# Gated linear attention: block-wide gate sums by scan, factors applied to the projections in PSUM

### Which function is being tuned?

```python
log_a = log_sigmoid(gg @ w_gla_gate + b_gla_gate) / 16        # per token, 4 heads x 64
b = cumsum(log_a, within a chunk)                             # b_ref: middle of the chunk, b_last: its end
att     = (q * exp(b - b_ref)) @ (k * exp(b_ref - b)).T       # causal, inside the chunk
o_intra = att @ v
kv      = (k * exp(b_last - b)).T @ v
S       = exp(b_last) * S + kv                                # state, from chunk to chunk
o       = o_intra + (q * exp(b)) @ S_before                   # then rmsnorm, times silu(gr)
```

### Which lines change?

The gate projection and its logarithm move into the front and are done once for the 512 tokens of a block, with the gate's columns on the partitions and tokens along the free axis. Two scans on VectorE build the running sums; a scan's multiplier is 0 at the first token of each chunk and 1 elsewhere. Two subtractions form the differences to the middle and the end of each chunk, five activations form the factors. VectorE multiplies the projections of q and k with the factors as it takes them out of PSUM. The second projection of k is left out; TensorE transposes the factored k instead. In the ticks the steps 0, 1 and 2 of a chunk are gone and the others have new places. The softmax bound (bnd, bb) moves to later places in the front. New buffers lie in the MLP's arena, which is free in the front, and the staging of the prologue's modulation weights moves with it. The diff, cut to its core:

```diff
-GLA_STEPS = ((0, 0), (1, 2), (2, 4), (3, 5), (5, 5), (4, 7), (9, 7), (6, 7), (8, 8), (7, 10))
+GLA_STEPS = ((3, 0), (5, 0), (4, 2), (9, 2), (6, 2), (8, 3), (7, 5))
...
         if here:
+            s = self.wslot(("in", 1536, 16))
+            self.group("gg", n, 0, s)
             self.take(("qn", n), "A")
             add(("qn", n))
...
+                    if ch == 0 and tt == 0 and here:
+                        self.gz(n)
                     if ch == 0 and tt in (1, 3) and here:
+                        add(("gz2" if tt == 1 else "gz3", n))
+                    if ch and tt in (1, 3) and here:
                         add(("bnd" if tt == 1 else "bnd8", n))
-                    if ch and tt == 1 and here:
-                        self.take(("bb", n), "A")
-                        add(("bb", n))
...
             for i in range(4):
                 self.group("gr", n, i, sr)
                 self.group("gv", n, i, sv)
+                if i < 2 and not prev:
+                    add(("gz2" if i == 0 else "gz3", n))
+                if i == 2:
+                    self.take(("bb", n), "A")
+                    add(("bb", n))
             s = self.wslot(("in", 0, 512))
             for i in range(4):
                 self.group("qk", n, i, s)
             if prev:
                 self.tp(f, 1, 0, None)
-            for i in range(4):
-                self.group("kt", n, i, s)
-            if prev:
                 self.tp(f, 1, 1, None)
-            s = self.wslot(("in", 1536, 16))
-            self.group("gg", n, 0, s)
+            for hb in range(2):
+                self.take(("kct", n, hb), "A")
+            add(("kct", n))
         else:
             for half in range(2):
                 self.tp(f, 1, half, None)
+
+    def gz(self, n):
+        for blk in range(2):
+            self.take(("gz", n, blk), "A")
+        self.items.append(("gz", n))
...
-    gqT = R[:, 0, :].rearrange("p (k t) -> p k t", t=TB)
-    gkT = R[:, 1, :].rearrange("p (k t) -> p k t", t=TB)
-    gktok = R[:, 2, :].rearrange("p (a n) -> p a n", n=256)
+    kA = R[:, 2, 0:512].bitcast(BF16).rearrange("p (k t) -> p k t", t=TB)
+    kC = R[:, 2, 512:1024].bitcast(BF16).rearrange("p (a n) -> p a n", n=256)
...
+    gsp = arena[:, 2048:3072]
+    kCT = arena[:, 2048:2560].bitcast(BF16).rearrange("p (k t) -> p k t", t=TB)
+    cum = arena[:, 3072:4096]
+    eA, eK, eB, eC = [arena[:, i * 1024:(i + 1) * 1024] for i in range(4, 8)]
...
-                    if step == 0:
+                    if step == 3:
+                        k = begin(e, ("ba", c))
                         if tt == 0:
-                            e.wait_ge(wg_in, 32)
-                            freed(e, ("gg", g, 0))
-                        k = begin(e, ("bz", c))
-                        e.matmul(ps[k][:, 0:256], lhsT=ggT[0:17, csl], rhs=wg[0:17, :], start=True, stop=True).then_inc(full[k], 1)
-                    elif step == 1:
-                        k = begin(e, ("bc", c))
-                        e.wait_ge(lg_s, c + 1)
-                        e.matmul(ps[k][:, 0:256], lhsT=cf[:, 384:512], rhs=Lg[:], start=True, stop=True).then_inc(full[k], 1)
-                        k = begin(e, ("bt", c))
-                        for blk in range(2):
-                            mm = e.matmul(ps[k][:, blk * 128:(blk + 1) * 128], lhsT=Lg[:, blk * 128:(blk + 1) * 128], rhs=cf[:, 256:384], start=True, stop=True)
-                        mm.then_inc(full[k], 1)
-                    elif step == 3:
-                        k = begin(e, ("ba", c))
-                        e.wait_ge(gla_p, 6 * c + 6)
+                            freed(e, ("qk", g, 3))
                         for h in range(4):
-                            mm = e.matmul(ps[k][:, h * 128:(h + 1) * 128], lhsT=kA[:, h // 2, :], rhs=qAz[h % 2][:, h // 2, :], start=True, stop=True)
+                            mm = e.matmul(ps[k][:, h * 128:(h + 1) * 128], lhsT=kA[:, h // 2, csl], rhs=qAz[h % 2][:, h // 2, csl], start=True, stop=True)
...
+                elif kind == "gz":
+                    g = it[1]
+                    e.wait_ge(wg_in, 32)
+                    freed(e, ("gg", g, 0))
+                    for blk in range(2):
+                        k = begin(e, ("gz", g, blk))
+                        e.matmul(ps[k][:, :], lhsT=wg[0:17, blk * 128:(blk + 1) * 128], rhs=ggT[0:17, :], start=True, stop=True).then_inc(full[k], 1)
+                elif kind == "kct":
+                    g = it[1]
+                    freed(e, ("qk", g, 3))
+                    for hb in range(2):
+                        k = begin(e, ("kct", g, hb))
+                        for i in range(4):
+                            tt, blk = 2 * hb + i // 2, i % 2
+                            mm = e.matmul(ps[k][:, i * 128:(i + 1) * 128], lhsT=kCT[:, blk, tt * 128:(tt + 1) * 128], rhs=ident_b, start=True, stop=True)
                         mm.then_inc(full[k], 1)
...
-                elif kind == "qk" and it[2] < 2:
-                    _, g, i, _s = it
-                    if i == 0 and g:
+                elif kind == "gz":
+                    g = it[1]
+                    if g > 1:
+                        ready(e, ("f2", g - 2, 1, 3))
+                    else:
+                        ready(e, ("am", 11 if g else 3))
+                    for blk in range(2):
+                        k = ready(e, ("gz", g, blk))
+                        e.activation(out=gsp[:, blk * 512:(blk + 1) * 512], in_=ps[k][:, :], func=AF.Exp, scale=-1.0).then_inc(free[k], 1)
+                    freed(e, ("gz", g, 0))
+                    freed(e, ("gz", g, 1))
+                    e.activation(out=gsp, in_=gsp, func=AF.Ln, bias=1.0, scale=1.0).then_inc(lg_s, 1)
+                elif kind == "gz3":
+                    g = it[1]
+                    e.wait_ge(cum_s, 4 * g + 4)
+                    if g:
+                        freed(e, ("bkv", 4 * g - 1))
+                    e.activation(out=dec[:], in_=cum.rearrange("p (k c t) -> p k c t", k=2, t=128)[:, :, :, 127], func=AF.Exp, scale=-1.0 / 16.0)
+                    e.activation(out=eA, in_=gsp, func=AF.Exp, scale=-1.0 / 16.0)
+                    e.activation(out=eB, in_=cum, func=AF.Exp, scale=-1.0 / 16.0)
+                    e.activation(out=eK, in_=gsp, func=AF.Exp, scale=1.0 / 16.0)
+                    e.activation(out=eC, in_=eC, func=AF.Exp, scale=1.0 / 16.0).then_inc(ge_s, 1)
+                elif kind == "kct":
+                    g = it[1]
+                    if g:
                         e.wait_ge(x1_done, 8 * g)
-                    elif i == 0:
+                    else:
                         e.wait_ge(xs_done[0], 4)
-                    k = ready(e, ("qk", g, i))
-                    e.activation(out=gqT[:, i, :], in_=ps[k][:, :], func=AF.Identity, scale=0.125).then_inc(free[k], 1)
-                elif kind == "kt":
-                    _, g, tt, _s = it
-                    k = ready(e, ("kt", g, tt))
-                    e.activation(out=gktok[:, tt, :], in_=ps[k][:, 0:256], func=AF.Copy).then_inc(free[k], 1)
+                    for hb in range(2):
+                        k = ready(e, ("kct", g, hb))
+                        e.activation(out=kC[:, 2 * hb:2 * hb + 2, :], in_=ps[k][:, :].rearrange("p (a n) -> p a n", n=256), func=AF.Copy).then_inc(free[k], 1)
...
-                    if step == 0:
-                        k = ready(e, ("bz", c))
-                        e.activation(out=Lg[:], in_=ps[k][:, 0:256], func=AF.Exp, scale=-1.0).then_inc(free[k], 1)
-                        freed(e, ("bz", c))
-                        e.activation(out=Lg[:], in_=Lg[:], func=AF.Ln, bias=1.0, scale=1.0).then_inc(lg_s, 1)
-                    elif step == 1:
-                        k = ready(e, ("bt", c))
-                        bT3 = ps[k][:, 0:256].rearrange("p (k t) -> p k t", t=128)
-                        e.wait_ge(dv_b, 2 * c + 2)
-                        if c:
-                            freed(e, ("bkv", c - 1))
-                            e.wait_ge(gla_p, 6 * c)
-                        e.activation(out=dec[:], in_=bT3[:, :, 127], func=AF.Exp)
-                        for blk in range(2):
-                            e.activation(out=eA[:, blk, :], in_=bT3[:, blk, :], func=AF.Exp, bias=nbrf[:, blk:blk + 1], scale=1.0)
-                            e.activation(out=eK[:, blk, :], in_=bT3[:, blk, :], func=AF.Exp, bias=brf[:, blk:blk + 1], scale=-1.0)
-                        e.activation(out=eB[:], in_=bT3, func=AF.Exp).then_inc(free[k], 1)
-                        k = ready(e, ("bc", c))
-                        e.activation(out=eC[:], in_=ps[k][:, 0:256], func=AF.Exp).then_inc(free[k], 1)
-                    elif step == 9:
+                    if step == 9:
...
+            e.memset(scan1[:], 1.0).then_inc(ones_s, 1)
+            e.wait_ge(ones_s, 1)
+            e.memset(A(scan1, 0, [[512, 128], [128, 4]]), 0.0)
...
-                elif kind == "qk" and it[2] >= 2:
```

(113 more changed lines are left out.)

### What did one profiled run look like?

The page is one execution under the profiler, slowest core; times in us unless marked ns, Lnnn a source line. Parts: engine busy times, 40 slices in busy tenths (PEclk is TensorE's granted clock), DMA queues, the critical chain, the costliest instruction groups (busy, mean ns, idle before and its releaser), DMA issues.

```text
span 4304.5 us, 68365 instructions; the slowest of 8 cores (4285.9 to 4304.5 us)
## 1 busy us (share of the span) xinstructions
PE 3856.2 (90%) x19926; PEld 1680.2 (39%) x19926; DVE 1963.3 (46%) x4418; ACT 2016.9 (47%) x4422; POOL 29.4 (1%) x48
## 2 busy tenths in 40 slices
PE   4666999999999999999999989999998989999988
PEld 1222444343344434334343434344343434434334
DVE  1232455464355545454364546444354645444342
ACT  1232544546543454636544453645644453655631
POOL 1000000000000000000000000000000000000000
PEclk9877999999999999999999999999999999999999
DMA  9997344342354535252353534243343535244234
GB/s 172 161 179 173 99 128 147 102 146 87 109 157 137 148 122 153 83 173 89 99 166 119 167 109 157 89 160 97 105 157 121 158 98 178 87 126 140 79 127 137
DMA packets 486913, 563.85 MB, mean 131 GB/s; under 512 B 29231, under 2 KB 448255, under 8 KB 486564
## 3 DMA queue, kind: packets, MB, share of 16 engines
q1 hardware_dynamic: 458052, 533.43, 40.4%
q0 software_dynamic: 28512, 26.04, 5.6%
HBM read 548.76 MB, written 61.90 MB: 142 GB/s over the span
## 4 chain that ended last, share of the span: by engine, by line
PE 74%; ACT 7%; DVE 7%; issue 6%; DMA 5%; SPq 1%; DVEq 0%; ACTq 0%
PE ps L762 24%; PE ps L799 18%; PE ps L770 9%; PE ps L918 6%; PE ps L789 4%; PE ps L897 4%; DMA s_arena<-w_ada 3%; ACT s_Pt L1104 2%; PE ps L722 2%; PE ps L906 2%; ACT s_arena L1118 1%; ACT s_on L1083 1%; PE ps L818 1%; PE ps L749 1%; DMA toep<-s_x 1%
## 5 line engine op out<-in xcount | busy, mean ns | idle before, releaser
L762 PE MATMUL ps<-s_hT,s_wslot 128*128 128x512 bf16 x5632 | 1320.2, 386 | 38.1 <-ACT s_hT L988 24.9
L1104 ACT ACTIVATE s_Pt<-ps,s_nbias 128x512 bf16<-128x512 f32 (+3 forms) x1280 | 730.9, 625 | 476.4 <-PE ps L897 235.9
L799 PE MATMUL ps<-s_wslot,s_arena 128*128 128x512 bf16 x4096 | 933.0, 379 | 0.0
L762 PEld LDWEIGHTS ps<-s_hT,s_wslot 128*128 128x128 bf16 x5632 | 541.8, 99 | 674.4 <-issue 85.9
L1375 DVE TENSOR_TENSOR s_arena<-s_arena 128x512 bf16<-128x512 bf16 x512 | 217.1, 424 | 834.5 <-ACT s_arena L1118 833.1
L799 PEld LDWEIGHTS ps<-s_wslot,s_arena 128*128 128x128 bf16 x4096 | 397.8, 98 | 458.6 <-issue 0.2
L1118 ACT ACTIVATE s_arena<-ps 128x512 bf16<-128x512 f32 x512 | 306.7, 600 | 451.0 <-PE ps L762 449.5
L770 PE MATMUL ps<-s_wslot,s_hT 128*128 128x512 bf16 (+1 forms) x2048 | 400.0, 355 | 18.0 <-DMA s_wslot<-wb_in 18.0
L918 PE MATMUL ps<-s_Pt,s_Vint 128*128 128x512 bf16 (+3 forms) x1280 | 348.9, 354 | 7.5 <-ACT s_den L1114 4.0
L969 ACT ACTIVATE s_arena<-s_x 128x1024 bf16<-128x1024 f32 x128 | 135.3, 1057 | 461.6 <-DVE s_x L1280 246.5
L897 PE MATMUL ps<-s_Qt,s_Kt 64*128 64x512 bf16 (+3 forms) x1280 | 249.2, 356 | 44.4 <-ACT s_Pt L1104 41.0
(11 more groups left out here) (158 smaller groups left out, 3244.8 us busy)
## 6 DMA issues: line engine op xcount, KB each, us to landing
s_wslot<-wb SPq DMA_DIRECT2D x256, 1024.0 KB, 5.6
s_wslot<-wb_in SPq DMA_DIRECT2D x96, 1024.0 KB, 5.8
s_R<-x SPq DMA_DIRECT2D x128, 512.0 KB, 9.7
s_wslot<-wb_out SPq DMA_DIRECT2D x32, 1024.0 KB, 8.5
out<-s_x SPq DMA_DIRECT2D x64, 512.0 KB, 4.6
s_arena<-w_ada SPq DMA_DIRECT2D x12, 2048.0 KB, 29.6
wb<-w_ff POOLq DMA_DIRECT2D x16, 1024.0 KB, 98.1
wb_in<-w_in POOLq DMA_DIRECT2D x6, 1024.0 KB, 65.9
```

Of the source, the lines that this page charges most:

```text
L762: mm = e.matmul(ps[k][:, :], lhsT=wv(sl)[:, kc, c0:c0 + 128], rhs=hT[w][:, kc, :], start=(kc == 0), stop=(kc == 7))
L799: mm = e.matmul(ps[k][:, :], lhsT=uT[:, fc, tt * 128:(tt + 1) * 128], rhs=wv(sl)[:, fl, :], start=(fc == 0), stop=(fc == 31), skip_group_c ...
L1104: e.activation(out=Pt[:, (2 * st + par) % NPT, lo:TB], in_=ps[k][:, lo:TB], func=AF.Exp, bias=nbias[:, h:h + 1], scale=1.0).then_inc(free[ ...
```

### How long did it take before?

| what | value |
|---|---|
| time, median of 3 runs | 4305.5 us (4302.02 to 4570.18) |
| the profiled execution | 4306.06 us, its span 4304.5 us |
| spans of the 8 cores | 4285.9 to 4304.5 us |
| mean granted TensorE clock | 0.964 to 0.966 |
| TensorE (PE) busy | 3856.2 us, 90% |
| VectorE (DVE) busy | 1963.3 us, 46% |
| ScalarE (ACT) busy | 2016.9 us, 47% |
| chain that ended last | PE 74%, ACT 7%, DVE 7%, issue 6%, DMA 5% |

### What did the forecast say?

The prediction took TensorE, busy for 90% of the span, and its waits as the bound: 4305 - 119 (work removed) - 130 (waits removed) + 55 (new waits) = 4111, say 4110 us, range 4045 to 4200.

### What happened to the run time?

The edit saved 4.1% of the run time.

The changed kernel takes 4127.9 to 4129.8 us (median of four executions 4129.1) against 4302.0 to 4305.5 us (median 4303.8): a ratio of 0.9592, 95% interval 0.9577 to 0.9607, so 4.1% or about 175 us less. The profiled execution took 4127.9 us with a span of 4125.9 us.

The account below looks back on a forecast made before the run.

Parts of the forecast that it names:

- The second projection of k: Projection work taken off TensorE by the change, 58.5 us, counted as part of the 119 us of work removed.
- The f32 sums: Two sums with triangular matrices on TensorE in the chunk steps, 43.9 and 41.8 us, counted at about 60.
- Waits removed: TensorE's waits for factor products, a PSUM bank and the softmax bound: 130 of 167 us taken as won.
- the two waits of the chain: TensorE's waits in the chunk steps: 78.9 us for factor products, 55.9 for a PSUM bank held by the output norm.
- The third wait: TensorE's 31.8 us wait for the softmax bound, expected to go as its product moves behind the projections.
- The load of ScalarE and VectorE in the ticks: Chunk steps: ScalarE loses many small activations, counted as nothing; no gain from lighter VectorE load was listed.
- Work removed: TensorE loses the second projection of k and two f32 sums: 144 us together, 119 net with overlap counted.
- Transposing the factored k back: New TensorE work, about 10 us by estimate, with the wider gate product giving about as much back.
- New waits: Front: 13 us more VectorE work a block; TensorE waits 5 us with block choice, elsewhere 1 to 2; about 55.
- The way to the other side: Slow scan, whole 20 us VectorE queue before the MLP's transposes: 320 us back, near 4375; over 2% slower: chance 0.03.

### Why was the prediction right?

The prediction was 4110 us in a range of 4045 to 4200; 4129.1 us were measured. The direction, the size and the bound (TensorE, and what it waits for) held. That the sum came within 20 us is in part luck: several of its terms were wrong by about 50 us, and the errors cancelled. The part of a block with the steps of the attention and the MLP (64 ticks) gained more than was forecast, and the projections ahead of it (the front) gave 78 us back, where the removed projection and the new waits had been forecast to be about even.

**The main cause.** The change took the per-chunk chain of the gate (sums on TensorE, factors on ScalarE, products on VectorE) out of the ticks, where TensorE had to wait for it in the middle of a dense stream. The ticks of 15 blocks went from 2609.0 to 2359.4 us, and TensorE's idle time in them from 246 to 107. The waits are the largest part: with a stand-in for the chain put back on constants the kernel took 4343.1 to 4345.6 us, with the same operations but no wait of TensorE for them 4187.7 and 4202.2, so the waits are worth 141 to 158 us. The f32 sums put back alone cost 52 us (4181 us). The load on the other engines, together with the old places of the steps, costs the remaining 58 to 74. Chain and sums put back make about 268 us, 257 of them in the ticks, against 250 found there: the stand-in is somewhat dearer than the chain it stands for.

- **Waits removed: 130 of 167 us forecast.** For the two waits of the chain (for its last product, and for a PSUM bank that the output norm still held; 135 us as idle time), 141 to 158 were measured with the stand-in. The mechanism was right; what was missed is that a wait can cost more than its idle time, since TensorE can run at 1.2 instead of 2.4 GHz behind it. With the waits and the load put back the same 19126 products kept it busy for 3775.5 instead of 3712.2 us, with the load alone for 3724.8 to 3733.8 on five cores. In the kernel before itself this part was small: of its 48 waits of 1.0 to 2.7 us for the chain's last product with MLP products behind them, 8 were followed by eight such products that took 2.7 to 3.6 us, the other 40 by eight at full speed (1.90 us). The third wait, 31.8 us for the softmax bound, is gone from the trace; no run tried it alone.
- **The load of ScalarE and VectorE in the ticks: counted as nothing.** It is worth up to 58 to 74 us, together with the places of the steps. This was the first miss: ScalarE was busy for about half of the span, which says nothing of the blocks in which the softmax attention keeps it busiest. TensorE's wait for ScalarE's exponentials fell from 41.0 to 22.4 us with the change, and was 38.9 with the load put back.
- **Work removed: 119 us forecast.** The f32 sums were right in size: about 60 forecast, 52 measured. The second projection of k, 58.5 us, was not worth anything by itself, as long as VectorE holds the front up: with that work put back between the two halves of the transposes the kernel took 4119 us, 10 less than without. Without it TensorE waits at that place for VectorE, and then runs at the lower clock. This was the second miss, the step from "busy time removed" to "time removed". Transposing the factored k back, put at 10 us and as even with the wider gate product, measured 16.9 us of busy time, against 17.6 to 9.6 for the gate product.
- **New waits: 55 us forecast.** The mechanism was the one named, VectorE's queue in the front, and its length was right: 12 products of about 0.68 us, two scans of 1.21 us and two subtractions of 1.22 us make 13 us a block, as estimated. The waits were mis-sized and mostly misplaced. Forecast were 5 us a block in the eight fronts in which the softmax attention also chooses its blocks, where VectorE is busy during the output projection, and 1 to 2 elsewhere. Measured were 3.5 us in each of those eight, in and just behind that projection, but 94.2 us at the MLP's transposes, 5.5 to 6.5 us in each of 15 blocks, with that choice or without. In all, TensorE's idle time in the fronts rose by 105 us. The queue stands there without the choice too: VectorE starts the products after two other projections ("gr" and "gv"), whose activations and products alternate between ScalarE and VectorE at about 3 us a tile. With eight of the twelve products made small the kernel took 4063 to 4075 us; with scans and subtractions left out, 4071 to 4078.
- **The way to the other side** (a scan several times slower than a plain operation, and the whole queue ahead of the MLP's transposes) came in its place but not in its size: the scan takes 1.21 against 0.69 us.

Added up: -52 for the sums, about -150 for the waits and about -66 for the load and places make -268 by the middles of the runs' ranges; +78 in the fronts make -190, where -175 was measured.

### What carries over to other kernels?

Work that is taken off the bounding engine is worth its time only if that engine is not about to wait at the same place: look for the next wait on the engine that gets new work, and put a price on it by phase (here ticks -250, fronts +78) and not by sums over the whole span. Moving a dependent chain out of a dense stream of products can pay more than the idle time that the waits show, since products behind some of the waits run at the lower clock; how many do has to be read from the trace (8 of 48 in the kernel before). A batch of evictions in a row on one engine should be shorter than what the other engine has to do before it needs the banks back, or independent work should stand between.

### What did the runs show of the hardware?

A TensorE that waited 6.5 us ran the next 16 transposes in 1.86 instead of 1.05 us and eight products of 512 columns in 3.20 instead of 1.89 us. Filling that wait with 3.65 us of products of no use made the kernel 10 us faster, which had not been expected to be more than a draw.

Shorter waits were followed by either level. Two places in the kernel before, a wait of TensorE and the MLP products behind it:

```profile
759.32 0.38 PE L827 MATMUL ps<-s_qAz,s_kA 128*128 128x128 bf16 x4 [1.84 <-DVE s_kC L1323]
...
759.87 3.33 PE L762 MATMUL ps<-s_hT,s_wslot 128*128 128x512 bf16 x8
...
1775.32 0.38 PE L827 MATMUL ps<-s_qAz,s_kA 128*128 128x128 bf16 x4 [2.47 <-DVE s_kC L1323]
...
1775.87 1.90 PE L762 MATMUL ps<-s_hT,s_wslot 128*128 128x512 bf16 x8
```

After 1.84 us of waiting eight products took 3.33 us, after 2.47 us 1.90. The length of the wait alone does not tell which it will be; what else decides was not tried.

A scan of 512 columns on VectorE took 1.21 us, as long as a plain operation on 1024.
